# Two groups of modulation columns moved from the hybrid layer into the first feed-forward stage

**Profiler page.** The page is one execution under the profiler, slowest core; times in us unless marked ns, Lnnn a source line. Parts: engine busy times, 40 slices in busy tenths (PEclk is TensorE's granted clock), DMA queues, the critical chain, the costliest instruction groups (busy, mean ns, idle before and its releaser), DMA issues.

```text
span 3096.4 us, 48541 instructions
## 1 busy us (share of the span) xinstructions
PE 3009.0 (97%) x20737; PEld 2758.7 (89%) x20737; DVE 2331.3 (75%) x2678; ACT 1719.8 (56%) x1967; POOL 74.0 (2%) x143
## 2 busy tenths in 40 slices
PE   9999999999989999899989999999999999999999
PEld 8999899999879998899988888888888888899999
DVE  6887778788657567654677888888898888766675
ACT  5435443544435445444646777777777777555453
POOL 0110001010000000000000000000000000000000
PEclk9999999999999999999999999999999999999999
DMA  8885468686613543255315999999999899533353
GB/s 335 291 310 199 157 255 301 221 300 239 211 55 143 215 167 136 76 197 191 137 62 213 364 348 343 366 347 336 367 350 360 339 355 366 213 123 123 123 199 115
DMA packets 112381, 739.27 MB, mean 239 GB/s; under 512 B 12480, under 2 KB 12480, under 8 KB 32160
## 3 DMA queue, kind: packets, MB, share of 16 engines
q1 hardware_dynamic: 92304, 662.77, 57.3%
q0 software_dynamic: 19856, 73.34, 6.7%
HBM read 735.01 MB, written 1.05 MB: 238 GB/s over the span
## 4 chain that ended last, share of the span: by engine, by line
PE 81%; DVE 9%; DMA 4%; ACT 4%; issue 2%; SPq 0%; DVEq 0%; ACTq 0%
PE ps L559 60%; PE ps L558 19%; DMA ring<-in_w 3%; DVE wlo L2977 3%; ACT whi L1984 2%; PE ps L568 2%; DVE AF L2956 1%; DVE att L2965 1%; DVE T L2947 0%; DVE gf L2959 0%; DVE hl L2947 0%; DVE AF L2947 0%; ACT cv L1969 0%; DMA ring<-in_r 0%; DVE cv L2956 0%
## 5 line engine op out<-in xcount | busy, mean ns | idle before, releaser
L2977 DVE TENSOR_TENSOR wlo<-ring,whi 128x2048 fp32r<-128x2048 f32 x620 | 1416.3, 2290 | 404.0 <-ACT whi L1984 403.3
L1984 ACT ACTIVATE whi<-ring 128x2048 fp32r<-128x2048 f32 x620 | 1184.5, 1914 | 330.5 <-issue 168.6
L559 PE MATMUL ps<-whi,AR 128*128 128x512 f32 (+1 forms) x2884 | 911.3, 392 | 0.3 <-DVE AF L2947 0.3
L559 PE MATMUL ps<-hh,whi 128*128 128x256 f32 x2336 | 660.8, 283 | 0.0
L559 PE MATMUL ps<-hl,whi 128*128 128x256 f32 x2336 | 653.3, 280 | 0.0
L559 PE MATMUL ps<-hh,wlo 128*128 128x256 f32 x2336 | 653.1, 280 | 0.0
L559 PEld LDWEIGHTS ps<-whi,AR 128*128 128x128 f32 x2884 | 535.5, 188 | 115.5 <-issue 0.8
L559 PE MATMUL ps<-wlo,AR 128*128 128x512 f32 (+1 forms) x1442 | 556.9, 386 | 0.0
L559 PEld LDWEIGHTS ps<-hh,whi 128*128 128x128 f32 x2336 | 439.0, 188 | 5.1 <-issue 1.8
L559 PEld LDWEIGHTS ps<-hl,whi 128*128 128x128 f32 x2336 | 439.0, 188 | 1.5 <-issue 1.0
L559 PEld LDWEIGHTS ps<-hh,wlo 128*128 128x128 f32 x2336 | 438.5, 188 | 0.5
(11 more groups left out here) (268 smaller groups left out, 3392.6 us busy)
## 6 DMA issues: line engine op xcount, KB each, us to landing
ring<-in_w SPq DMA_DIRECT2D x620, 1024.0 KB, 5.0
rring<-in_r POOLq DMA_DIRECT2D x135, 512.0 KB, 4.8
first<-in_r SPq DMA_DIRECT2D x8, 512.0 KB, 18.4
ring<-in_r SPq DMA_DIRECT2D x4, 512.0 KB, 8.0
rring<-in_r SPq DMA_DIRECT2D x3, 512.0 KB, 17.4
AF<-in_mem SPq DMA_DIRECT2D x1, 1024.0 KB, 7.6
X<-in_x SPq DMA_DIRECT2D x1, 1024.0 KB, 16.3
AF<-in_cst POOLq DMA_DIRECT2D x1, 1024.0 KB, 5.3
```

The source lines that it names most:

```text
L559: return self.e.matmul(out, l, r, start=start, stop=stop)
L1984: self.e.activation(N.whi[:, c % HB, :], N.ring[:, c % RING, :], ACT.Copy).then_inc(N.sem["hi"], 1)
L2977: self.e.tensor_tensor(N.wlo[:, c % HB, :], N.ring[:, c % RING, :], N.whi[:, c % HB, :].bitcast(F32), ALU.subtract).then_inc(N.sem["lo"], 1)
```

**Starting point.**

| what | value |
|---|---|
| time, median of 3 runs | 3099.71 us (3097.51 to 3101.0) |
| time of the profiled execution | 3098.23 us |
| its span in the profile | 3096.4 us |
| TensorE busy | 3009.0 us (97%) |
| VectorE busy | 2331.3 us (75%) |
| ScalarE busy | 1719.8 us (56%) |
| 90 to 247 us (passes of the first feed-forward stage): TensorE / VectorE busy, DMA share | 155.84 / 136.00 of 157.00 us, 0.86 |
| 300 to 374 us (attention and output of the hybrid layer): the same | 65.76 / 55.25 of 74.00 us, 0.48 |

**Computes.**

```
c_act = silu(c)                                  # 1024 values
for l in range(2):
    mod = c_act @ ada_w[l] + ada_b[l]            # ada_w[l]: 1024 x 9216
    sh1, sc1, g1, sh2, sc2, g2, sh3, sc3, g3 = split(mod, 9)
    h = modulate(x, norm_g[l, 0], sh1, sc1)
    x = x + 0.5 * g1 * swiglu(h, ff_w13[l, 0], ff_w2[l, 0])   # l = 0: the first feed-forward stage
    h = modulate(x, norm_g[l, 1], sh2, sc2)
    x = x + g2 * (hybrid_conv_mla(h, ...) if l == 0 else nsa_attention(h, ...))
    h = modulate(x, norm_g[l, 2], sh3, sc3)
    x = x + 0.5 * g3 * swiglu(h, ff_w13[l, 1], ff_w2[l, 1])
...                                              # two more blocks
```

**Modification.** The first feed-forward stage takes twelve groups (48 quarters) where it took ten (40), and the hybrid layer none where it took two. The groups' order, sizes and number stay, and so does everything behind the hybrid layer. In the hybrid layer the steps of VectorE's quarters, TensorE's transposes and GpSimd's counting go, and the accumulator stays `cv`.

```diff
-                self.ffn(key, ((10, 8), (8, 2))[l][j], coef=(l, 8 if j else 2))
+                self.ffn(key, ((12, 8), (8, 2))[l][j], coef=(l, 8 if j else 2))
 # TensorE, hybrid
-        groups = range(self.adan, self.adan + 2)
-        self.adan += 2
-        for g in groups:
-            self.ada(g, 0)
-            self.ada(g, 1)
...
             yield_all(gb2)
             self.mark("hy_in")
-            self.ada_sums(groups[0])
             yield
...
-        self.base, self.acc = 0, N.gs
+        self.base = 0
...
         self.out_proj("hyout", "hy_w_out", "hyo", coef=(0, 5), parts=(2,))
-        self.ada_sums(groups[1])
-        self.acc = N.cv
         self.need_mod(0, 5)
 # VectorE, hybrid
         def conv_side():
             self.chunk()
-            self.ada_quarter(g0, 0)
             yield
             gated(2)
-            self.ada_quarter(g0, 1)
             yield
             self.chunk()
             taps(0)
-            self.ada_quarter(g0, 2)
             yield
             taps(1)
-            self.ada_quarter(g0, 3)
             yield
...
-            self.ada_sums(g0)
             self.chunk()
...
-            self.ada_quarter(g1, 0)
-            yield
-            self.ada_quarter(g1, 1)
-
-        self.acc = N.gs
+            yield
+
         self.attend([Heads("hyat", HYBRID, done=self.put_nat(0, 64, 4))], conv_side())
         self.to_T("hyT", 4, "hyo", 4)
         self.need_mod(0, 5)
-        self.ada_quarter(g1, 2)
-        self.chunk()
-        self.ada_quarter(g1, 3)
-        self.ada_sums(g1)
-        self.acc = N.cv
+        self.chunk()
         self.chunk()
 # GpSimd, hybrid
-        for _ in range(2):
-            self.ada(self.adan, 0)
-            self.ada(self.adan, 1)
-            self.adan += 1
```

More of the change, by code:

```diff
@@ L3462, in hybrid @@
         self.chunk()
-        g0, g1 = range(self.adan, self.adan + 2)
-        self.adan += 2
         def conv_side():
             self.chunk()
-            self.ada_quarter(g0, 0)
             yield
             gated(2)
-            self.ada_quarter(g0, 1)
             yield
```

**Predicted.** TensorE was taken to set the end in the first feed-forward stage, VectorE a close second. Waits of +11.6 us, less 3.2 in the hybrid layer, made +8.4; about 1.5 more gave 3109.5 us, range 3103 to 3116.

**Outcome.** Run time stayed within half a per cent, up by 0.34%.

The changed kernel takes 3111.19 us (median of 8 runs, 3107.28 to 3118.24), the kernel before 3101.53 us beside it. The ratio is 1.0034, 95% interval 1.0023 to 1.0045: slower by 10.5 us (7.1 to 14.0); the two medians by themselves differ by 9.7 us. The profiled execution took 3107.28 us, the lowest of the eight.

A forecast was written before the change was run, and what follows sets the result against it.

The forecast's parts named there:

- TensorE's wait at the turn: First feed-forward stage, third, sixth and ninth pass: TensorE waits for VectorE's group before its transposes; about 4.2 us, +11.6 summed.
- the late fourth load: Third pass: the load, issued near 137 once the first quarter is done, lands near 142, wanted at 140: 2 us more.
- the four quarters' work: Third pass, behind the gate product: VectorE's four quarters take about 0.5 + 7 x 0.79 = 6.0 us.
- the 4.83 us for six scaled adds: VectorE's pace, read as the third pass: six scaled adds in 4.83 us, used to time the four quarters.
- VectorE running nearly full: VectorE's load after the change: together with slower load landings it adds about 1.5 us.
- The hybrid layer, forecast as -3.2 us: Hybrid layer: TensorE gets back only waits made by VectorE's queue, 2.02 and 1.15 us; its eight transposes only move.
- The net: Whole kernel: +11.6 us in the first stage and -3.2 in the hybrid layer give +8.4, plus about 1.5.
- strongest way to the other side: Earlier load, most hybrid-layer waits gone: loss of 5 us meets gain of 5, time 3100; faster overall given 0.05.

**Why the prediction was right.**

**The main cause.** With the two moved groups, three of the nine passes have a whole group, four quarters (a 512 KB load and 1.55 us of VectorE's work each), in a row behind VectorE's gate product (of the two up projections), and TensorE turns that group with four transposes right after the pass's down projection. There are three raw buffers, so the fourth quarter's load is issued only when the first is done; VectorE waits for it, TensorE waits for VectorE (4.19, 4.83 and 3.91 us, where one wait of 1.14 stood before), and then works at half clock for 4.9, 3.2 and 3.2 us. The first stage grew by 18.6 us: 11.8 of waits, 5.7 of half clock, about 0.9 of eight transposes. The hybrid layer gave back 5.2. The kernel is slower by 10.5 us (7.1 to 14.0), and 3109.5 was forecast, in a range of 3103 to 3116.

**TensorE's wait at the turn, forecast as 4.2, 4.2 and 4.3 us, 11.6 more than before: right.** It was 12.9 us in all, 11.8 more. The forecast gave about 2 us of a wait to the late fourth load and the rest to the four quarters' work. Both parts were shown by taking the load away: with the fourth quarter added from a resident tile the three waits were 2.25 us each, 6.75 in all, and the first stage was 10.0 us shorter than in the changed kernel. With all loads kept and three quarters ahead of the gate product the whole kernel took 1.0016 times the kernel before (1.0006 to 1.0025), not 1.0034 (1.0023 to 1.0045). One reading of the forecast was off without harm: the 4.83 us for six scaled adds is a row of the ninth pass; the third pass has four in 3.18 us, 0.80 each as well.

**The clock: missing.** The forecast put 1.5 us for late loads and a full VectorE, and nothing for what a wait does to TensorE's speed behind it. The rows give 5.7 us at half clock. With the waits filled by matmuls on a resident tile the clock stayed up behind them, and the first stage was 4.7 us shorter with VectorE's work unchanged. The Trainium skill, "TensorE: Matmul & The Clock Gate", section "Part 1: The HAM clock gate", says that an idle array falls back to 1.2 GHz and sustained work brings 2.4 GHz back; the trace agrees, with 0.50 behind the three waits of 3.91 to 4.83 us and 1.00 before them.

**VectorE running nearly full: a term of its own.** The forecast had it in the 1.5 us, and no run gives a price for it in the changed kernel; the changed orders show that it is there. With the turns of the three passes one pass later the waits came back at the next pass's turns (3.75 and 3.16 us), because VectorE was late there: at most 2.6 us of the 3.75 were late loads, and at least 1.2 its own work. With three quarters ahead of the gate product and five turns later, a wait of 3.51 us and its half clock were left, and the first stage was 6.3 us longer than before.

**The hybrid layer, forecast as -3.2 us: it gave back 5.2.** The forecast counted two waits of TensorE for VectorE, 2.02 and 1.15 us. The first went as said. The second did not: it became 1.65. TensorE's wait ahead of the first scores shrank from 2.73 to 1.09 us, and the half-clock stretch of the kernel before, worth some 1.7 us, is gone; neither was foreseen. All waits of the stretch went from 8.2 to 5.7 us, and the eight transposes left it (about 0.9), as the forecast said they would; with the clock's 1.7 us that makes 5.1 of the 5.2. The gain was 5.1 to 5.2 us in five of the six changed kernels that were profiled. In the sixth, with the waits of the first stage filled, it was 2.4: there the wait ahead of the first scores was 2.29 us and half clock came back, with no group in the hybrid layer. So these two, some 3.3 us of the gain, cannot be put down to the moved groups alone; what makes them is open.

**The net.** +8.4 us was summed from rows, and 1.5 added, 9.9 in all. The two stages make +13.4 us in the profiles. From the 8.4 one comes close to that (13.2) with 0.2 more of waits, 5.7 of clock and 0.9 of transposes in the first stage, and 2.0 more of gain in the hybrid layer. That the middle of the forecast lies within 2 us of the measured time is partly luck: the missing terms partly cancel, the rest of the kernel, which the change does not touch, was 4.9 us shorter in the profiled pair, and the interval is 7 us wide. The forecast's strongest way to the other side, a gain of 5 us against a loss of 5, came half: the gain was 5.2, the loss of the first stage 18.6.

**What to carry to other kernels.**

Side work that is dealt out evenly over passes is not even in its deadlines: look for the pass where one more unit falls behind the step that the main engine waits for, and count how many units in a row the buffers can feed, since the load of the first one beyond the buffer count is issued only when the first unit is done (here a load of 4.9 us from issue to use, of which VectorE stood idle for 1.6 to 2.1 us). A wait of TensorE costs more than its length where the clock falls behind it, so read the granted clock right behind each new wait. Before you move work onto an engine because its share looks free, subtract from its idle time what is only the wait for its partner in the same pass: of VectorE's 21 us of idle time from 90 to 247 us in the kernel before, 6.3 us were nine waits of 0.7 us for ScalarE, one in each pass.

**What the runs showed of the hardware.**

The fall of the clock did not go by the wait's length alone. Behind six waits of 3.51 to 4.83 us in the first stage TensorE worked at half clock at once. Behind one of 3.75 us the turn still ran at full speed (0.63 us for four transposes) and the clock fell 0.6 us later; behind one of 3.16 us it stayed up. Behind waits of 2.23 and 2.25 us TensorE worked at full clock in four of five cases, and the clock fell once, 1.5 us after the work had begun again. Half clock lasted 4.9 us in one case of the changed kernel and 3.2 in the two others, so the same kind of wait cost 1.6 to 2.4 us beyond itself.

The time of one execution tends to go with the clock of the whole of it: among eight executions of the changed kernel the mean granted clock was 0.986 to 0.990, and the two longest (3118.24 and 3114.46 us) had 0.987 and 0.986 where the shortest (3107.28 us) had 0.989. Half clock behind single waits is one part of that, in the first stage 5.7 us; where the rest of it comes from was not looked into.
